# In-projections with split operands, and layer 1's modulation vectors in the dense feed-forward

## The diff under test

The in-projection and q, k and v go through `split3`. Their weights are cut into 20 units of 128 x 1024 elements a layer. ScalarE copies a unit rounded into one of two buffers (`proj_split`), GpSimd writes the remainder over the ring's slot, and TensorE takes both. h gets a high part from ScalarE and a remainder from VectorE (`proj_low`). The first group of tiles is two instead of four. The convolution's gating product moves from GpSimd to the tile's evacuation on VectorE. Of layer 0's modulation pieces the last four, and all 24 of layer 1, are now made in the dense feed-forward.

```diff
+SUBS, SUB_FIRST, SUB_LATE = 2 * MOD_ITEMS, 2 * MOD_FIRST, 20
+EARLY_MODS = [(0, n) for n in range(SUB_FIRST, SUB_LATE)]
+LATE_MODS = [(0, n) for n in range(SUB_LATE, SUBS)] + [(1, n) for n in range(SUBS)]
+QKV_UNIT, CF_UNIT, UNITS = 8, 12, 20
...
+        def unit_weights(l, u):
+            x = (u % 2) * KT * P
+            if QKV_UNIT <= u < CF_UNIT:
+                i = u - QKV_UNIT
+                hi = view(proj, T1 + x, 2, 512)
+                both = [view(t, item(("win", l, 2)), KT, 512)[:, 2 * i:2 * i + 2, :] for t in (ring, ring_lo)]
+                return ("win", l, 2), hi, both
+            _, it, col = IN_TILES[u if u < QKV_UNIT else u - CF_UNIT + len(RW_TILES)]
+            hi = view(proj, T1 + x, KT, P)
+            both = [view(t, item(("win", l, it)), KT, 512)[:, :, col:col + P] for t in (ring, ring_lo)]
+            return ("win", l, it), hi, both
...
             def first_tiles(l):
-                        groups = [(name, col, h) for name, _, col in RW_TILES[:4] for h in range(2)]
+                        groups = [(u, h) for u in range(2) for h in range(2)]
...
+                    ws = [unit_ready(l, u) for u in range(2)]
                     for k in range(KT):
-                        pe.wait_ge(s_h, norm1_count(l, halves[0], k))
-                            ins = mm(b[:, 0:HALF], w[:, k, col:col + P], hT[:, k, HALF * h:HALF * (h + 1)],
-                                     start=(k == 0), stop=(k == KT - 1))
+                        pe.wait_ge(s_h1lo, proj_count(l, halves[0], k))
+                            ins = split3(b[:, 0:HALF], [x[:, k, :] for x in ws[u]],
+                                         [x[:, k, HALF * h:HALF * (h + 1)] for x in h1], k == 0, k == KT - 1)
...
+            def in_tile(l, name, u):
+                w = unit_ready(l, u)
+                for h in range(2):
+                    b = psum[order.open(pe, ("in", l, name, h))]
+                    for k in range(KT):
+                        ins = split3(b[:, 0:HALF], [x[:, k, :] for x in w],
+                                     [x[:, k, HALF * h:HALF * (h + 1)] for x in h1], k == 0, k == KT - 1)
+                    end(ins)
...
-                for j in range(NT):
-                    b = psum[order.open(pe, ("qkv", l, j))]
-                    for k in range(KT):
-                        ins = mm(b[:, :], hT[:, k, P * j:P * j + P], w[:, k, :], start=(k == 0), stop=(k == KT - 1))
-                    end(ins)
+                banks = [psum[order.open(pe, ("qkv", l, j))] for j in range(NT)]
+                for i in range(CF_UNIT - QKV_UNIT):
+                    w = unit_ready(l, QKV_UNIT + i)
+                    for j in range(NT):
+                        for x in range(2):
+                            k = 2 * i + x
+                            ins = split3(banks[j][:, :], [y[:, k, P * j:P * j + P] for y in h1], [y[:, x, :] for y in w],
+                                         k == 0, k == KT - 1)
...
+            def proj_split(l, u):                          # ScalarE
+                name, hi, (src, _) = unit_weights(l, u)
+                wait_item(act, name)
+                wait_unit_free(act, l, u)
+                ac(hi, src, ACT.Copy).then_inc(s_uhi, 1)
...
+            def proj_low(l, cols, h, k):                   # VectorE
+                ve.wait_ge(s_h1hi, proj_count(l, h, k))
+                v.tensor_tensor(h1[1][:, k, cols], h1f[:, k, cols], f32(h1[0][:, k, cols]), ALU.subtract).then_inc(s_h1lo, 1)
...
+            def proj_split(l, u):                          # GpSimd
+                pool.wait_ge(s_uhi, UNITS * l + u + 1)
+                _, hi, (src, lo) = unit_weights(l, u)
+                g.tensor_tensor(lo, src, f32(hi), ALU.subtract).then_inc(s_ulo, 1)
...
-                g.tensor_tensor(conv_u[:, :, 3 + CTX:3 + TOK], bcT[:, :, CTX:TOK], bxT[:, :, CTX:TOK], ALU.mult).then_inc(s_cu, 1)
```

More of the change, by code:

```diff
@@ L555, in build @@
         T3 = HT
[L556 to L569, removed]
+        rT = view(arena, RKV, 2, TOK)
+        kT_ = view(arena, RKV + 1280, 2, TOK)
+        vT = view(arena, RKV + 2560, 2, TOK)
+        kkT = view(arena, RKV + 3840, 2, TOK)
+        waT = view(arena, RKV + 5120, TOK)
+        gdT = view(arena, RKV + 5760, TOK)
+        v_tok = view(arena, H1LO, NT, 4, HD)
+        tmp = view(arena, H1LO + 1280, 2, TOK)
+        rk = view(arena, H1LO + 2560, 2, TOK)
+        lw = view(arena, H1LO + 2560, 2, 2, TOK)
+        aT = view(arena, T1, 2, 2, TOK)
+        bbT = view(arena, BB, 2, TOK)
+        kk2 = view(arena, V1, 2, TOK)
         qkv = view(arena, T2b, NT, 512)
@@ L650, in build @@
         x_tok = view(arena, 2 * GW + KT * TOK, NT, D)
[L651 to L655, removed]
+        mod_first = [view(arena, H1LO + SLOT * i, KT, 512) for i in range(MOD_FIRST)]
+        mod_part = view(arena, H1LO + SLOT * MOD_FIRST, MOD_FIRST, 512)
+        silu_pad = view(arena, H1LO + SLOT * MOD_FIRST + MOD_FIRST * 512, KT, 32)
+        rt_part = view(arena, H1LO, TOK)
+        router_pad = view(arena, TAIL + 1024, KT, 32)
         gate_dif = sb("gate_rows", D)
@@ L859, in load_mod @@
                 def load_mod(*subs):
-                    for n in subs:
-                        m = n - SUB_FIRST + (SUBS - SUB_FIRST) * l
+                    for n in subs if l == 0 else ():
+                        m = n - SUB_FIRST
                         if n >= SUB_FIRST + 2:
@@ L889, in _ @@
                 for it in items:
-                    if l == 0 and (it[0] in ("up", "down") or it[:2] == ("mod", 1)):
+                    if l == 0 and it[0] in ("up", "down", "mod"):
                         load(it)
@@ L1085, in dense @@
                         end(ins)
-                        if (p, c, t, h) == (0, 0, 1, 1):
-                            mod_sub(1, SUB_FIRST - 1)
+                        if p < 2 and (t, h) == (1, 1):
+                            late_mod(n)
                         elif (p, c, t, h) == (2, 0, 1, 1):
@@ L1203, in _ @@
                 first_tiles(l)
-                mod_sub(l, SUB_FIRST)
-                in_tiles(l, RW_TILES[4:], SUB_FIRST + 2)
+                for n in range(2, len(RW_TILES)):
+                    in_tile(l, RW_TILES[n][0], n)
+                    if l == 0 and n >= 3:
+                        mod_sub(l, SUB_FIRST + n - 3)
                 if l == 0:
                     pe.wait_ge(s_tables, 16)
-                wait_item(pe, ("win", l, 2))
-                w = view(ring, item(("win", l, 2)), KT, 512)
-                for j in range(NT):
-                    b = psum[order.open(pe, ("qkv", l, j))]
-                    for k in range(KT):
-                        ins = mm(b[:, :], hT[:, k, P * j:P * j + P], w[:, k, :], start=(k == 0), stop=(k == KT - 1))
-                    end(ins)
-                    if j < 4:
-                        mod_sub(l, SUB_FIRST + 5 + j)
-                in_tiles(l, CF_TILES, SUB_FIRST + 9)
+                    mod_sub(l, SUB_FIRST + 5)
+                banks = [psum[order.open(pe, ("qkv", l, j))] for j in range(NT)]
[6 more added lines that the diff above has]
+                                         k == 0, k == KT - 1)
+                        if k == KT - 1:
+                            end(ins)
+                    if k < KT - 1:
+                        ins.then_inc(s_qu, 1)
+                if l == 0:
+                    mod_sub(l, SUB_FIRST + 6)
+                for n, (name, _, _) in enumerate(CF_TILES):
+                    in_tile(l, name, CF_UNIT + n)
+                    if l == 0 and 1 <= n <= 5:
+                        mod_sub(l, SUB_FIRST + 6 + n)
                 for ct in range(2):
@@ L1226, in _ @@
                     end(ins)
+                pe.wait_ge(s_kq, l + 1)
+                for ct in range(2):
+                    for h in range(2):
+                        b = psum[order.open(pe, ("kks", l, ct, h))]
+                        end(mm(b[:, 0:HALF], blk, kk2[:, ct, HALF * h:HALF * (h + 1)], start=True, stop=True))
                 pe.wait_ge(s_rk, l + 1)
@@ L1231, in _ @@
                         end(mm(b[:, 0:HALF], blk, rk[:, ct, HALF * h:HALF * (h + 1)], start=True, stop=True))
-                pe.wait_ge(s_kq, l + 1)
-                for ct in range(2):
-                    for h in range(2):
-                        b = psum[order.open(pe, ("kks", l, ct, h))]
-                        end(mm(b[:, 0:HALF], blk, tmp[:, ct, HALF * h:HALF * (h + 1)], start=True, stop=True))
                 pe.wait_ge(s_cache, 32 * (l + 1))
@@ L1757, in norm1_first @@
                     end(ac(mod_part[:, i, :], b[:, :], ACT.Copy))
+                for u in range(2):
+                    proj_split(0, u)
                 for h in range(2):
@@ L1777, in shift @@
                     for vec, lo, hi in HALF_SEGS[h]:
-                        ins = ac(hT[:, k, lo:hi], hT[:, k, lo:hi], ACT.Identity, bias=mod[:, k, vec:vec + 1])
```

(125 more changed lines are left out.)

231 lines of the change are left out of this document (125 added, 106 removed).

## What the kernel has to compute

```python
def modulate(h, shift, scale):
    return h * (1.0 + scale) + shift

def token_mixers(h, p, rope=None, ctx=None):
    proj = jnp.einsum('btd,dn->btn', h, p['w_in'])       # D_MODEL 1024 -> IN_WIDTH 2496
    (aq, ak, av, bx, bb, bc, cr, ck, cv, cwd, cad, cgd, dx) = jnp.split(proj, offsets, axis=-1)
    ...
    conv = short_conv(bx, bb, bc, p['conv_w'])            # u = bc * bx, three taps, times bb

for l in range(DEPTH):
    mp = jnp.split(jax.nn.silu(c_ctx) @ mod_w[l] + mod_b[l], 6, axis=-1)
    ms = jnp.split((jax.nn.silu(c) @ mod_w[l] + mod_b[l])[:, None, :], 6, axis=-1)
    out_p, (kc, vc, sc) = token_mixers(modulate(rms_norm(xp, norm1_w[l]), mp[0], mp[1]), p)
    xp = xp + mp[2] * out_p
    ...
    hp = modulate(rms_norm(xp, norm2_w[l]), mp[3], mp[4])
    ...                                                   # dense or experts, gated by mp[5]
```

## Where the time went without the edit

| what | value |
|---|---|
| median of 3 runs | 2197.73 us (2197.27 to 2200.69) |
| span of the profiled execution | 2193.5 us, beside 2197.27 us for the fastest of the three timed runs |
| TensorE busy | 2054.5 us, 94% |
| VectorE busy | 1203.3 us, 55% |
| ScalarE busy | 712.8 us, 32% |
| GpSimd busy | 265.5 us, 12% |
| chain of waits, share of TensorE | 82% |
| chain, lines L1030, L1013 and L1213 (in-projections) | 10%, 3%, 3% |
| layer 0's in-projection | 45.3 to about 235 us |
| dense feed-forward | about 560 to 1046 us |
| layer 1's in-projection | 1049.7 to about 1236 us |

### One profiled run, no edit

How to read it: one execution, slowest core, us unless ns; L and a number is a source line. 1 busy time by engine, 2 the same in 40 slices (tenths; PEclk the granted TensorE clock), 3 DMA queues, 4 the chain that set the end, 5 groups by cost and what they waited for, 6 DMA issues and landing times.

```text
span 2193.5 us, 48386 instructions
## 1 busy us (share of the span) xinstructions
PE 2054.5 (94%) x20626; PEld 1778.1 (81%) x20626; DVE 1203.3 (55%) x2449; ACT 712.8 (32%) x1256; POOL 265.5 (12%) x377
## 2 busy tenths in 40 slices
PE   6999898889999999999999988889889999999996
PEld 3757688876899999999656678886589899899995
DVE  3467764544766323223676864544466666666664
ACT  3010344331612122122211143331344444444442
POOL 0000225420000000000000323520001011010110
PEclk9999989999999999999999989999989999999998
DMA  8254020000344222211444202000266566666665
GB/s 309 98 194 152 24 80 7 4 4 1 116 154 154 77 78 77 77 59 39 135 150 141 79 4 82 4 4 1 96 216 215 195 218 207 198 210 217 197 218 187
DMA packets 190657, 256.58 MB, mean 117 GB/s; under 512 B 9168, under 2 KB 141728, under 8 KB 190272
## 3 DMA queue, kind: packets, MB, share of 16 engines
q1 hardware_dynamic: 185456, 237.32, 31.5%
q0 software_dynamic: 4992, 16.13, 3.0%
HBM read 239.26 MB, written 16.78 MB: 117 GB/s over the span
## 4 chain that ended last, share of the span: by engine, by line
PE 82%; DVE 8%; issue 3%; DMA 3%; ACT 2%; POOL 1%; DVEq 0%; SPq 0%; ACTq 0%; POOLq 0%
PE bank L1039 40%; PE bank L1351 10%; PE bank L1030 10%; PE bank L1594 6%; PE bank L1013 3%; PE bank L1213 3%; DMA ring<-in_moe_w 2%; PE bank L996 1%; PE bank L1292 1%; PE bank L1340 1%; PE bank L953 1%; DVE arena L2668 1%; PE bank L1317 1%; DVE arena L2612 1%; PE bank L1280 1%
## 5 line engine op out<-in xcount | busy, mean ns | idle before, releaser
L1039 PE MATMUL bank<-g_hi,w_hi 128*128 128x224 f32 (+1 forms) x1376 | 394.7, 287 | 10.1 <-issue 6.4
L1039 PE MATMUL bank<-g_hi,w_lo 128*128 128x224 f32 (+1 forms) x1376 | 392.7, 285 | 2.2 <-issue 2.1
L1039 PE MATMUL bank<-g_lo,w_hi 128*128 128x224 f32 (+1 forms) x1376 | 392.5, 285 | 0.0
L2398 DVE TENSOR_TENSOR w_lo<-ring,w_hi 128x1024 fp32r<-128x1024 f32 x192 | 232.3, 1223 | 141.8 <-ACT w_hi L2101 141.7
L1351 PE MATMUL bank<-arena 64*64 64x64 f32 (+1 forms) x8640 | 262.8, 226 | 30.0 <-issue 18.5
L1351 PEld LDWEIGHTS bank<-arena 64*64 64x64 f32 x8640 | 247.2, 134 | 42.6 <-issue 23.1
L1039 PEld LDWEIGHTS bank<-g_hi,w_hi 128*128 128x128 f32 x1376 | 265.9, 193 | 12.8 <-issue 7.7
L1039 PEld LDWEIGHTS bank<-g_hi,w_lo 128*128 128x128 f32 x1376 | 265.9, 193 | 2.8 <-issue 2.8
L1039 PEld LDWEIGHTS bank<-g_lo,w_hi 128*128 128x128 f32 x1376 | 265.9, 193 | 0.2
L2101 ACT ACTIVATE w_hi<-ring 128x1024 fp32r<-128x1024 f32 x192 | 202.3, 1060 | 137.3 <-PE bank L1039 121.8
L1039 PE MATMUL bank<-h_hi,w_hi 128*128 128x320 f32 x704 | 218.5, 310 | 0.0
(11 more groups left out here) (307 smaller groups left out, 2894.4 us busy)
## 6 DMA issues: line engine op xcount, KB each, us to landing
ring<-in_moe_w SPq DMA_DIRECT2D x100, 1024.0 KB, 6.2
arena<-in_mod_w SPq DMA_DIRECT2D x40, 1024.0 KB, 5.3
ring<-in_ffn_w SPq DMA_DIRECT2D x30, 1024.0 KB, 7.3
ring<-in_w_in SPq DMA_DIRECT2D x16, 1024.0 KB, 7.5
ring<-in_w_out SPq DMA_DIRECT2D x8, 1024.0 KB, 8.4
ring<-in_mod_w SPq DMA_DIRECT2D x8, 1024.0 KB, 6.1
ring<-in_dft SPq DMA_DIRECT2D x4, 1024.0 KB, 8.8
ring<-in_w_in SPq DMA_DIRECT2D x4, 896.0 KB, 10.5
```

Source lines behind the costliest of these rows:

```text
L1039: ins = mm(out, lhs[x], rhs[y], start=(first and i == 0), stop=(last and i == 2))
L2398: v.tensor_tensor(dst[1], src, f32(dst[0]), ALU.subtract).then_inc(s_lo2, 1)
```

## A guess before measuring

TensorE was taken to bound the kernel through both in-projections. 2197.7 - 69 (shorter products) + 24 (given back) - 8 (gating) = about 2145 us, taken as 2149 for unseen waits at the new buffers; range 2133 to 2170 us.

## Timing with the edit

The kernel now needs 1.2% less time.

The changed kernel takes 2171.53 us (median of four runs, 2167.10 to 2179.97) against 2197.50 us: a ratio of 0.9881, 95% interval 0.9851 to 0.9912. That is 26 us or 1.2% less, clear of the spread of the runs but a small gain, where 49 us were forecast (likeliest 2149 us, range 2133 to 2170). The median lies 1.5 us above the range; two of the four runs lie inside it. The profiled execution took 2167.10 us, its span is 2165.3 us.

What follows compares the result with a forecast made beforehand.

Steps and rivals of the forecast that it cites:

- Layer 0's in-projection: Layer 0, first tile to the `bonus` matmuls: forecast about 28 us shorter, with 4 x 0.79 us of modulation matmuls moved out.
- the one on layer 0: Layer 0's in-projection: VectorE's sums, about 6.5 us, nearly fill a step of 7.9 us, so 4 us are lost.
- The 5 us forecast as open before the third weight unit: Each layer's in-projection: the third unit's ScalarE copy, about 1.1 us, and GpSimd subtraction, 2.31 us, lie open, with waits 5 us.
- The shorter products: Both in-projections: a tile takes 7.1 us instead of 8.72, q/k/v 27.5 instead of 34.9; 36 + 33 = 69 us removed.
- Layer 1's give-back at the start: Layer 1's in-projection: 5 us from first tiles paced by h's high part and remainder, 5 us open at the third unit.
- The modulation matmuls that moved: Dense stage: their 0.79 us each is paid again there, where TensorE hides VectorE's sums; no change in total.
- The convolution's gating off GpSimd's chain: After the projection in each layer: gating leaves GpSimd's chain, 4 us a layer, 8 us gained.
- the high part and remainder of h: Start of the in-projections: the first tiles start some 3 us later for them, then are paced by them, 5 us a layer.
- the rival with too few weight buffers: In-projections: two buffers cannot hide copy and subtraction, 6 us open in each of 40 units, 240 us, 2370 us; slower 0.03.

## Afterwards

### Why the prediction was right on the direction and too low on the time

The two spans differ by 28 us. Layer 1's in-projection gives most of it: to its last product it is 37 us shorter (190.8 to 153.8 us), as its products are shorter and its modulation sums went to the dense part. The mixers give 8 us, and all behind layer 1's mixers 7.6. The output projection and dense part take back 19.4 us, and the later first tile 6.1. Layer 0's in-projection was forecast to be 28 us shorter and became 1 us shorter (189.3 to 188.1 us to its last product).

The main cause of that shortfall: VectorE and GpSimd shut each other out in layer 0's in-projection. With GpSimd's subtractions there replaced by a ScalarE copy, and nothing else changed, the stretch to the `bonus` matmuls took 168.8 us instead of 191.7 and the kernel 2146.7 us instead of 2171.5; with 14 of VectorE's 16 sums a piece left out instead, 164.8 us and 2141.1 us.

- The step that failed is the one on layer 0: that VectorE's sums, 6.5 us a piece, nearly fill a TensorE step of 7.9 us and so cost 4 us. It priced GpSimd's subtraction and VectorE's sums each by itself, from rows in which the two hardly met (14 sums took 5.7 us there, and one GpSimd operation on 1024 elements 2.31 us). Together, 14 sums took 7.8 instead of 5.6 us, so a step with sums became 9.3 us (110.6 to 119.9), and the turn-taking cost 23 us in all (191.7 - 168.8).
- That 4 us is also the difference between the two runs above (168.8 - 164.8) is chance. With GpSimd out of the way, the sums cost nothing in the ordinary steps, and a wait of 6.36 us at one place that the forecast had not: two modulation pieces stood back to back before q, k and v, with no product between them to hide the sums of the second. In the changed kernel TensorE idles 8.45 us there. With that piece moved behind q, k and v, these end 13 us earlier, but the in-projection gains only 5.5 us (kernel 2166.4 us), because the next pieces wait in their turn.
- The 5 us forecast as open before the third weight unit were 11 us in layer 0 (66.7 to 77.8; TensorE stood idle for 9.9 of them): the subtraction stood 7 us behind two pieces of sums. With VectorE made to wait once for GpSimd, that in-projection took 8.4 us less, and the kernel 2161.9 us.
- The waits cost clock too, which no term of the forecast held. From 77.8 to 84 us, right after the 9.9 us of idling, the granted clock was 0.53 of full speed, so mostly at the level of 1.2 GHz, and from 84 us on 1.00, that is 2.4 GHz; 96 matmuls took 16.96 us. With GpSimd idle and TensorE waiting only 1.4 us there, it was 1.00 and the same 96 took 14.35 us. The loss does not follow the length of the wait: they took 15.82 us after 2.8 us of idling with most sums left out, and 15.72 us after 9.6 us with ScalarE's square roots taken first. Over the stretch I estimate 8 us: 16.96, 8.69, 30.02 and 8.70 us against 14.20, 7.15, 27.98 and 7.15 us for the same matmuls at full clock.
- The shorter products (about 7.1 us a tile in place of 8.72, 27.5 us for q, k and v in place of 34.9) were right. Layer 1, whose in-projection has no sums beside it any more, shows it: everything behind its first two units is one unbroken run of 128.26 us, where 14 x 7.1 + 27.5 = 127 us follow from the forecast.
- Layer 1's give-back at the start (10 us forecast) was 7 us: between the dense part's end and the third unit lie 25.6 us, 14.2 of them TensorE's work, and 4.3 us lay there before.
- The modulation matmuls that moved were forecast to cost TensorE their 0.79 us each again in the dense part. That part and the output projection grew by 19.4 us, 15.8 of them these 20; the other 3.6 us no run isolates.
- The convolution's gating off GpSimd's chain was forecast at 4 us a layer: behind the last product the mixers became 4.8 and 3.1 us shorter, 8 us in both as forecast.
- The first tile came 6.1 us late, where 3 us were forecast for the high part and remainder of h. Those cost 1.7 us: from the reciprocal's start to the first tile it was 6.4 us before and 8.1 after. Another 2.4 us are an order that the forecast left out: ScalarE waited for the first weights until 39.4 us and copied them until 41.4 before it took the roots. The last 2.0 us are TensorE's matmuls for the norm, ahead of the roots, which ended at 40.3 instead of 38.3 us; that end moved between 37.7 and 40.9 us from one kernel's trace to the next, and no run isolates why. With the roots taken first, turn-taking with GpSimd's first subtractions lost 1.8 of the 2.4 us again.
- The price named for the rival with too few weight buffers does not follow from its own terms: 2145 + 240 is 2385 us and not 2370. The rival did not come true: with most sums left out, copies and subtractions stayed hidden.

The turn-taking has a rule behind it. The Trainium skill, in "SBUF — State Buffer", section "SBUF: two separate sides", says that VectorE and GpSimd share one pair of ports under an exclusive lock: when a VectorE instruction has two inputs in SBUF and the GpSimd one reads SBUF, as the sums and subtractions here do, the one that starts first holds it for its whole instruction and the other blocks fully. By that rule one subtraction of 2.4 us beside the sums costs them up to its whole length; the trace agrees, with 7.78 against 5.63 us. In the other direction the measured wait is longer than the one instruction of the rule: GpSimd was held up for a whole run of sums of 0.48 us each, 9.46 us instead of 2.4.

Left open: layer 1's output projection and all behind it took 689.5 us instead of 697.1, and between 687.6 and 691.5 us in the five other kernels with the split in-projections. The one trace of the kernel before has the only long value. In the experts its chain passes four times through the landing of expert weights (13.55 to 13.80 us each, the first at 1684.92 us), and those of the others never do; what that cost, and whether the change is behind it, no run isolates. So up to 7.6 of the 28 us between the two spans may not be the change's.

The Trainium skill, in "Perfetto Trace Analysis", section "Per-engine timelines", advises against trusting the span of a GpSimd instruction. Here the span of 9.46 us fits its neighbours at both ends: ScalarE's copy ended at 68.23 us, the subtraction stands from 68.30 to 77.76 us, and TensorE started at 77.80 us.

### What to carry to other kernels

Before work is given to GpSimd because it looks idle, lay its instructions beside VectorE's: two elementwise operations that each fit a step need not fit it together. Where both read SBUF, as here, add their times as if one engine did both. When TensorE's step is shortened, look for the loop that was hidden under it (here one sums buffer between VectorE and TensorE) and compare the loop's length with the new step. A place where two such pieces stand back to back shows it even when the loop fits everywhere else (6.36 us here with GpSimd out of the way).

### What the runs showed of the hardware that was not expected

A run of VectorE instructions without a gap keeps GpSimd out for the whole run, not for one instruction. Sums of 481 ns each follow every 0.40 us, so their records overlap, and a subtraction that arrives inside such a run ends 2.2 to 2.3 us behind the run's end: 9.46 us long at 68.30, 5.82 us at 199.94, where VectorE's run ended at 203.5 us, and 4.25 us at 65.83 where VectorE was made to stop at 67.88 us. One that arrives during the two operations (TENSOR_SCALAR, 95.67 to 96.28 us) that open a piece, at 96.00 us, gets in at once (2.54 us), and VectorE's 14 sums take 7.78 us. The opening of the second piece at 69.4 us, in the middle of the long run, did not let the waiting subtraction in; why is open. So whether a subtraction arrives ahead of the first of the 14 sums or behind it decides whether it takes 2.5 us or, in these three cases, 4.3 to 9.5 us.
